# Where VectorE takes the first transposition and masked corner of the first solved tile

## The chip, the cores and the metric

The kernel runs as one program on the 8 cores of one Trainium2 chip. Each core holds the whole input and produces its own slice of 256 of the 2048 output rows; the recurrent part is computed by every core for the whole sequence. The metric is the device time in microseconds (us) of the slowest core. Each core has five engines with instruction streams of their own: TensorE (PE; its weight loads are listed as PEld), VectorE (DVE), ScalarE (ACT), GpSimd (POOL) and SyncE (SP), which issues most transfers. An engine works through its stream in order and waits on semaphores that the others raise.

## The reference

One layer of a streaming encoder. One combined projection feeds two groups of heads, a gated delta rule (GDN) and a latent attention (MLA); after them come an output projection, a gated feed-forward and a gated per-layer embedding.

```python
h = x @ w_in
q, k, v, z, b, a, c_q, c_kv, k_r = jnp.split(h, IN_SPLITS, axis=-1)
qkv = jax.nn.silu(causal_dwconv(jnp.concatenate([q, k, v], -1), conv_w))
...
# gated_delta_rule, per head and chunk
lower = jnp.where(tri_strict, jnp.einsum('nbhid,nbhjd->nbhij', k_beta, k) * decay, 0.0)
sol = lax.linalg.triangular_solve(lower + jnp.eye(CHUNK, dtype=f32), rhs,
                                  left_side=True, lower=True, unit_diagonal=True)
...
def step(state, xs):
    v_new = u_c - jnp.einsum('bhck,bhkv->bhcv', w_c, state)
    o = jnp.einsum('bhck,bhkv->bhcv', q_c, state) + jnp.einsum('bhij,bhjv->bhiv', attn_c, v_new)
    state = state * jnp.exp(gl)[..., None, None] + jnp.einsum('bhck,bhcv->bhkv', k_c, v_new)
```

The change lies in the triangular solve.

## The kernel before

The first stage, `prefix`, computes the combined projection and the delta rule together. The latent stages and the tail (output projection, feed-forward, embedding) follow one after another, with all engines meeting between stages.

**The projection** is 55 units (a block of 512 tokens times a 128-wide part of the weights), each of 8 pieces. A piece is three matmuls (L570 to L572), as inputs and weights are split into a high and a low part. Ahead of unit `n`, ScalarE makes `w_hi` (L800) and VectorE `w_lo` (L1026) from weights that were loaded. Once unit `n` is made, ScalarE copies it out of PSUM (`leave`, L815 to L817), VectorE runs a convolution of four instructions over it (L1040 once, L1043 three times), and ScalarE applies silu in groups (L840, L843). Weights `n` can be loaded once `w_lo(n - 2)` is made.

**The delta rule** works on 16 tiles of 128 tokens in steps. In step `r`, tile `r` is prepared (up to its matrix `L`), tile `r - 1` has its 16 by 16 diagonal blocks inverted by GpSimd (`substitute`, L353 to L363, between transfers through memory that SyncE issues) and is spread out into `U` by VectorE (`spread`, L1144), tile `n = r - 2` is solved, and tile `t = r - 3` advances the state. So the first solved tile, `n = 0`, is solved in step 2, in which no tile yet advances.

**Solving a tile** takes levels `l = 0, 1, 2`. At each level:
- TensorE's `s_z` multiplies `L` with a part of `U` (L657), for two pairs of heads;
- VectorE's `s_t` transposes `U` into `T` (L1156) and its `s_z` copies the product, masked by a corner pattern, into `Z` (L1165; L1168 at the last level);
- TensorE's `s_y` multiplies `T` and `Z` (L673; L675 at the last level);
- VectorE's `s_u` subtracts that from `U` (L1176; L1178 at the last level), and the next level begins.

**The order** is written out by hand. Each step has 12 points, and a plan (`projection_plan`) gives each point its share of projection pieces (`go_on(r, i)` on TensorE) and of the work beside them (`along(r, i)` on the other engines). Around the fixed points stand the delta rule's parts. By this plan, points 0 to 3 of step 2 give TensorE 7 pieces, which need no weights made in these points. They give ScalarE `leave(16)` and `w_hi(19)`, and VectorE only `w_lo(19)`, all at point 3. The convolution of unit 16 follows at point 4. The last point of step 1 gives VectorE the convolution of unit 15, and ScalarE the silus of units 13 to 15. Unit 19 is begun by TensorE at the last point of step 2.

On TensorE, `s_z(n, 0)` stands between points 0 and 1 for `n > 0` and after point 3 for `n = 0`; `s_y(n, 0)` follows point 3 in every step.

Of the kernel before, what the change touches and what calls it, by code (L numbers as in the profile page):

```python
# [87 lines left out]
def reached(eng, sem, count):  # L88

    if count > 0:  # L90
        eng.wait_ge(sem, count)
# [61 lines left out]
def prefix(nc, a, hT, tables, blocks_L, blocks_U, mix):  # L153
# [24 lines left out]
    with ExitStack() as ctx:  # L178
# [112 lines left out]
        def own(m):  # L291
            return m >= OWN_T0
# [26 lines left out]
        def twice(ap):  # L319
            return ap.unsqueeze(1).broadcast_to([P, 2, P])  # L320

        def right(ap, l):

            return ap.rearrange("p h (n two f) -> p h n two f", two=2, f=LEVELS[l])[:, :, :, 1, :]

        def packed_right(ap, l):
            return ap.rearrange("p h (n f) -> p h n f", f=LEVELS[l])

        def steps():

            for r in range(-1, LAST_STEP):
                m, e, n, t = (x if 0 <= x < TILES else None for x in (r, r - 1, r - 2, r - 3))
                yield r, m, e, n, t
# [31 lines left out]
        def masks(eng, m):  # L365

            eng.wait_ge(dec_done, m + 1)
            reached(eng, L_done, m)
            eng.tensor_tensor(dec[:, 0], dif[:, m % 2], each(below[:]), ALU.mult).then_inc(masked, 1)
            if own(m):  # L370
                reached(eng, attn_done, own_of(m))
                eng.tensor_tensor(dec[:, 1], dif[:, m % 2], each(upto[:]), ALU.mult).then_inc(masked_q, 1)
# [645 lines left out]
        def _(dve):  # L1018
# [27 lines left out]
            def along(r, i):  # L1046
                for kind, n, k in planned(r, i, "dve"):
                    if kind == "x":
                        x_low(n, k)
                    elif kind == "w":  # L1050
                        w_low(n)
                    else:
                        convolve(n)
                gates(r, i)
# [57 lines left out]
            def p_norms(m):  # L1112
                p_kdec(m)
                p_newton(m)
                p_factors(m)
# [21 lines left out]
            def spread(e):  # L1137

                shape = [P, HEADS, NB, BASE]
                if e == 0:  # L1140
                    dve.wait_ge(mask_sem, N_MASKS)
                dve.wait_ge(u_loaded[e % 2], 16 * (e // 2 + 1))
                reached(dve, tr_done, e - 1)
                dve.tensor_tensor(U[:, e % 2].rearrange("p h (r i) -> p h r i", i=BASE),  # L1144
                                  u_blk[:, e % 2].unsqueeze(2).broadcast_to(shape),
                                  diag[:].rearrange("p (r i) -> p r i", i=BASE).unsqueeze(1).broadcast_to(shape),
                                  ALU.mult).then_inc(u_done, 1)

            def s_t(n, l):

                if l == 0:
                    dve.wait_ge(u_done, n + 1)
                for g in range(2):
                    reached(dve, yp_done[g], STEPS_U * n + l)
                    reached(dve, u_step[g], STEPS_U * n + l)
                    dve.transpose(T[:, PAIR[g]], U[:, n % 2, PAIR[g]]).then_inc(t_made[g], 1)  # L1156

            def s_z(n, l):
                for g in range(2):
                    if l < NL:  # L1160
                        dve.wait_ge(zp_done[g], STEPS_U * n + l + 1)
                    else:
                        dve.wait_ge(t_made[g], STEPS_U * n + l + 1)
                    if l < NL:
                        op = dve.tensor_tensor(packed_right(Z[:, PAIR[g], 0:HALF], l), packed_right(solve_ps[g][:, 2:4, 0:HALF], l),  # L1165
                                               right(twice(corner[:, l]), l), ALU.mult)
                    else:
                        op = dve.tensor_copy(Z[0:HALF, PAIR[g], 0:HALF], solve_ps[g][0:HALF, 2:4, 0:HALF])  # L1168
                    op.then_inc(z_done[g], 1)

            def s_u(n, l):
                for g in range(2):
                    dve.wait_ge(yp_done[g], STEPS_U * n + l + 1)
                    if l < NL:
                        to = right(U[:, n % 2, PAIR[g]], l)
                        op = dve.tensor_tensor(to, to, packed_right(solve_ps[g][:, 0:2, 0:HALF], l), ALU.subtract)  # L1176
                    else:
                        op = dve.tensor_scalar(U[0:HALF, n % 2, PAIR[g], HALF:P], solve_ps[g][0:HALF, 0:2, 0:HALF], -1.0, None,  # L1178
                                               ALU.mult)
                    op.then_inc(u_step[g], 1)  # L1180

            def a_rhs(t):

                dve.wait_ge(ks_done, t + 1)
                dve.wait_ge(vb_done, t + 1)
                dve.wait_ge(made_done, 3 * (t + 1))
                reached(dve, tr_done, t)
                for h in range(HEADS):
                    op = dve.scalar_tensor_tensor(rhs[:, h], step_ps[:, h], made[:, t % VB_RING, 3, h:h + 1], vb[:, t % VB_RING, h],
                                                  ALU.mult, ALU.subtract)  # L1190
                op.then_inc(rhs_done, 1)

            def a_s(t):
                dve.wait_ge(kv_done, t + 1)
                dve.wait_ge(eg_done, t + 1)
                reached(dve, o_done, own_of(t))
                reached(dve, s_done, t)
                for h in range(HEADS):
                    op = dve.scalar_tensor_tensor(S[:, (t + 1) % 2, h], S[:, t % 2, h], eg_last[:, t % 4, h:h + 1], step_ps[:, h],
                                                  ALU.mult, ALU.add)  # L1200
                op.then_inc(s_done, 1)
# [16 lines left out]
            def a_gate(t):  # L1218
                dve.wait_ge(oT_done, own_of(t + 1))
                dve.wait_ge(z_done_sem, 1)  # L1220
                ts = slice(P * (t - OWN_T0), P * (t - OWN_T0 + 1))
                dve.scalar_tensor_tensor(mix[:, 0:HEADS, ts], b2[:], gnorm[:, 0:1], zT[:, :, ts], ALU.mult, ALU.mult).then_inc(mix_done, 1)
# [7 lines left out]
            for r, m, e, n, t in steps():  # L1230
                first, base, solve, advance = (x is not None for x in (m, e, n, t))
                if r == -1:
                    for i in range(POINTS):
                        along(r, i)
                    continue
                late = first and m > LATE
                if solve and n >= LATE:
                    spread(n)
                if advance:
                    a_rhs(t)  # L1240
                if solve and n > 0:
                    s_t(n, 0)
                    s_z(n, 0)
                along(r, 0)
                along(r, 1)
                if late:
                    p_norms(m)
                along(r, 2)
                if advance and t > 0 and own(t - 1):
                    a_gate(t - 1)  # L1250
                along(r, 3)
                if n == 0:
                    s_t(n, 0)
                    s_z(n, 0)
                if solve:
                    s_u(n, 0)
                    s_t(n, 1)
                if advance and t < TILES - 1:
                    a_s(t)
                along(r, 4)  # L1260
                if late:
                    masks(dve, m)
                along(r, 5)
                if solve:
                    s_z(n, 1)
                along(r, 6)
                if late:
                    p_lower(m)
                elif first:
                    p_norms(m)  # L1270
                along(r, 7)
                if solve:
                    s_u(n, 1)
                along(r, 8)
                along(r, 9)
                if solve:
                    s_z(n, 2)
                along(r, 10)
                if first and not late:
                    p_lower(m)  # L1280
                if solve:
                    s_u(n, 2)
                if base and e < LATE:
                    spread(e)
                if first and own(m):
                    p_attention(m)
                if advance and own(t):
                    a_norm(t)
                along(r, 11)
# [1211 lines left out]
```

## Time and profile before

| | |
|---|---|
| time, median of 3 runs | 1047.41 us (1046.78 to 1047.65) |
| time of the profiled execution | 1045.29 us |
| its span, first to last instruction of the slowest core (core 3) | 1043.6 us |
| spans of the 8 cores | 1033.9 to 1043.6 us |
| TensorE (PE) busy | 905.8 us, 87% |
| VectorE (DVE) busy | 637.7 us, 61% |
| ScalarE (ACT) busy | 482.1 us, 46% |
| GpSimd (POOL) busy | 275.4 us, 26% |
| mean granted TensorE clock, core 3 | 0.931 of full |

The time of an execution is 1.7 us more than its span; the profiled one was 2.1 us faster than the median. In the rows, a line such as L1165 is where the program issues an instruction, `out<-in` are the program's names, and a bracket at the end is how long the engine had been idle and what it had waited for.

### The profile page before, as it was taken

The numbers are of one execution on the slowest core, as the hardware profiler recorded it, in microseconds if no ns is written. First come the engines' busy times: TensorE is split into PE (matmuls) and PEld (weight loads), VectorE is DVE, ScalarE is ACT, GpSimd is POOL, SyncE is SP. The second block draws the span as 40 slices with busy tenths as digits, with TensorE's granted clock in tenths as the row PEclk, the third lists the DMA queues.
The fourth block names the chain that finished last, engine by engine and source line by source line (L and its number), as shares of the span: only waits on it lengthen the run. The fifth ranks groups of instructions, "written<-read, shape, count | busy, mean of one in ns | idle before, by whom it ended". The sixth has DMA issues, their size and how long they took to land. (4 is left out here: it accounts for less than half of the span.)

```text
span 1043.6 us, 15343 instructions; the slowest of 8 cores (1033.9 to 1043.6 us)
## 1 busy us (share of the span) xinstructions
PE 905.8 (87%) x5434; PEld 777.4 (74%) x5434; DVE 637.7 (61%) x1251; ACT 482.1 (46%) x1037; POOL 275.4 (26%) x572
## 2 busy tenths in 40 slices
PE   5997969989999999989935647889879899999986
PEld 4785758877877888878932535788868899998875
DVE  4783667657875787777536673444437855555473
ACT  4574535645555555664136352232334644444431
POOL 4800554264544555674301230000000000000001
PEclk9998979999999999989966767899989899999998
DMA  7336321612142222222017204000009555666601
GB/s 209 115 113 180 94 55 54 185 55 75 56 114 87 75 74 76 75 77 61 6 36 201 81 0 142 1 1 1 1 16 318 182 182 184 201 206 194 192 14 41
DMA packets 53947, 105.11 MB, mean 101 GB/s; under 512 B 22508, under 2 KB 23788, under 8 KB 53488
## 3 DMA queue, kind: packets, MB, share of 16 engines
q1 hardware_dynamic: 46672, 77.92, 24.2%
q10 hardware_dynamic: 7200, 26.22, 8.1%
q8 instruction: 44, 0.72, 0.3%
q14 instruction: 31, 0.25, 0.1%
HBM read 94.28 MB, written 9.83 MB: 100 GB/s over the span
## 5 line engine op out<-in xcount | busy, mean ns | idle before, releaser
L570 PE MATMUL pre_h<-pre_x_hi,pre_w_lo 128*128 128x512 f32 (+1 forms) x440 | 186.5, 424 | 19.7 <-DVE pre_w_lo L1026 9.1
L572 PE MATMUL pre_h<-pre_x_hi,pre_w_hi 128*128 128x512 f32 (+1 forms) x440 | 166.5, 378 | 0.0
L571 PE MATMUL pre_h<-pre_x_lo,pre_w_hi 128*128 128x512 f32 (+1 forms) x440 | 165.7, 377 | 0.0
L2303 DVE TENSOR_TENSOR tail_w_lo<-early_w_raw,tail_w_hi 128x1024 fp32r<-128x1024 f32 x84 | 101.5, 1222 | 61.5 <-ACT tail_w_hi L2222 61.5
L2222 ACT ACTIVATE tail_w_hi<-early_w_raw 128x1024 fp32r<-128x1024 f32 x84 | 87.5, 1055 | 59.0 <-PE tail_low_ps L2164 29.7
L570 PEld LDWEIGHTS pre_h<-pre_x_hi,pre_w_lo 128*128 128x128 f32 x440 | 85.8, 195 | 38.1 <-DVE pre_x_lo L1022 9.9
L1026 DVE TENSOR_TENSOR pre_w_lo<-pre_w_raw,pre_w_hi 128x1024 fp32r<-128x1024 f32 x55 | 73.2, 1332 | 59.5 <-ACT pre_w_hi L800 59.2
L2162 PE MATMUL tail_low_ps<-tail_xT_hi,tail_w_lo 128*128 128x256 f32 x352 | 100.7, 286 | 0.7 <-DVE tail_xT_lo L2356 0.7
L2163 PE MATMUL tail_low_ps<-tail_xT_lo,tail_w_hi 128*128 128x256 f32 x352 | 100.5, 286 | 0.0
L2164 PE MATMUL tail_low_ps<-tail_xT_hi,tail_w_hi 128*128 128x256 f32 x352 | 100.4, 285 | 0.0
L572 PEld LDWEIGHTS pre_h<-pre_x_hi,pre_w_hi 128*128 128x128 f32 x440 | 85.0, 193 | 15.8
L571 PEld LDWEIGHTS pre_h<-pre_x_lo,pre_w_hi 128*128 128x128 f32 x440 | 85.9, 195 | 14.4 <-issue 3.8
L1043 DVE SCALAR_TENSOR_TENSOR pre_conv<-pre_h_pad,pre_taps,pre_conv 128x512 f32<-128x512 f32 (+1 forms) x108 | 84.9, 786 | 3.8
L361 POOL TENSOR_TENSOR pre_part<-pre_blk,pre_inv 32x14 f32<-32x14 f32 (+6 forms) x224 | 80.9, 361 | 17.5
L363 POOL TENSOR_TENSOR pre_inv<-pre_inv,pre_part 32x14 f32<-32x14 f32 (+6 forms) x224 | 80.5, 359 | 17.5
L2109 POOL TENSOR_TENSOR tail_sig<-tail_sig,tail_y 128x512 f32<-128x512 f32 x2 | 3.3, 1679 | 255.6 <-DVE tail_sig L2414 255.6
L2162 PEld LDWEIGHTS tail_low_ps<-tail_xT_hi,tail_w_lo 128*128 128x128 f32 x352 | 68.5, 195 | 1.0 <-issue 1.0
L2163 PEld LDWEIGHTS tail_low_ps<-tail_xT_lo,tail_w_hi 128*128 128x128 f32 x352 | 68.5, 195 | 0.0
L2164 PEld LDWEIGHTS tail_low_ps<-tail_xT_hi,tail_w_hi 128*128 128x128 f32 x352 | 68.5, 195 | 0.0
L800 ACT ACTIVATE pre_w_hi<-pre_w_raw 128x1024 fp32r<-128x1024 f32 x55 | 58.0, 1057 | 6.0 <-DMA pre_w_raw<-w_in 6.0
L353 POOL TENSOR_TENSOR pre_inv<-pre_ident_b,pre_blk 32x256 f32<-32x256 f32 x16 | 15.9, 992 | 143.4 <-DMA pre_blk<-scratch_blocks_L 143.4
L1905 ACT ACTIVATE at_prob<-at_score_ps,at_top 128x512 f32<-128x512 f32 (+1 forms) x32 | 21.1, 673 | 57.0 <-DVE at_top L1948 57.0
(344 smaller groups left out, 2065.0 us busy)
## 6 DMA issues: line engine op xcount, KB each, us to landing
early_w_raw<-w_tail SPq DMA_DIRECT2D x84, 512.0 KB, 4.3
pre_w_raw<-w_in ACTq DMA_DIRECT2D x50, 512.0 KB, 3.9
pre_x_raw<-xT SPq DMA_DIRECT2D x32, 256.0 KB, 4.8
scratch_blocks_L<-pre_L SPq DMA_DIRECT2D x12, 256.0 KB, 2.2
pre_w_raw<-w_in SPq DMA_DIRECT2D x5, 512.0 KB, 5.0
scratch_hT<-pre_lat_out SPq DMA_DIRECT2D x8, 256.0 KB, 4.1
lat_kv<-scratch_hT SPq DMA_DIRECT2D x4, 512.0 KB, 7.6
tail_affine<-affine SPq DMA_DIRECT2D x2, 1024.0 KB, 9.3
```

What stands on the lines that cost most here:

```text
L361: eng.tensor_tensor(to, by, row, ALU.mult).then_inc(inv_step, 1)
L363: eng.tensor_tensor(rest, rest, to, ALU.subtract).then_inc(inv_step, 1)
L570: pe.matmul(acc, w_lo[:, slot, ws], x_hi[:, k, cols], start=(k == 0), stop=False)
L571: pe.matmul(acc, w_hi[:, slot, ws], x_lo[:, k, cols], start=False, stop=False)
L572: op = pe.matmul(acc, w_hi[:, slot, ws], x_hi[:, k, cols], start=False, stop=(k == KD - 1))
L1026: dve.tensor_tensor(w_lo[:, n % W_RING], w_raw[:, n % W_RAW], w_hi[:, n % W_RING].bitcast(F32), ALU.subtract).then_inc(w_lo_done, 1)
L1043: op = dve.scalar_tensor_tensor(to, src, tap, to, ALU.mult, ALU.add)
L2162: pe.matmul(to, w_lo[:, slot, ws], xT_hi[:, k], start=(k == 0), stop=False)
L2163: pe.matmul(to, w_hi[:, slot, ws], xT_lo[:, k], start=False, stop=False)
L2164: op = pe.matmul(to, w_hi[:, slot, ws], xT_hi[:, k], start=False, stop=(k == KD - 1))
L2222: act.activation(w_hi[:, u % RING], w_raw[:, u % RAW], ACT.Copy).then_inc(w_hi_done, 1)
L2303: dve.tensor_tensor(w_lo[:, u % RING], w_raw[:, u % RAW], w_hi[:, u % RING].bitcast(F32), ALU.subtract).then_inc(w_lo_done, 1)
```

## The change

VectorE's `s_t(0, 0)` and `s_z(0, 0)` move from after `along(2, 3)` to ahead of `along(2, 0)`, the place that they have in the steps of all other tiles. These are two transposes (L1156) and two masked copies (L1165). TensorE's stream, with its own special place for `s_z(0, 0)`, is not changed, and neither are the other engines' streams. No instruction is added or removed.

```diff
                 if advance:
                     a_rhs(t)
-                if solve and n > 0:
+                if solve:
                     s_t(n, 0)
                     s_z(n, 0)
                 along(r, 0)
...
                 along(r, 3)
-                if n == 0:
-                    s_t(n, 0)
-                    s_z(n, 0)
                 if solve:
                     s_u(n, 0)
                     s_t(n, 1)
```

## Rows read from the trace of the kernel before

**Rows 1.** Cores view: span and mean granted TensorE clock.
```profile
core 3: 1043.6 us, clock 0.931
```

**Rows 2.** Stretches of core 3: busy (instructions) of PE, PEld, DVE, ACT, POOL; clock, DMA.
```profile
130.00:150.00 20.00, 10.59 (x46) 9.06 (x46) 12.50 (x31) 6.09 (x20) 11.37 (x30) 0.66 0.15 43
```

**Rows 3.** Timeline of TensorE, core 3, step 2: start, duration, instruction, idle before.
```profile
129.41 0.40 PE L572 MATMUL pre_h<-pre_x_hi,pre_w_hi 128*128 128x512 f32 x1
132.74 1.97 PE L657 MATMUL pre_solve<-pre_U,pre_L 128*128 128x64 f32 x8 [2.93 <-DVE pre_U L1144]
141.38 1.97 PE L673 MATMUL pre_solve<-pre_Z,pre_T 128*128 128x64 f32 x8 [6.67 <-DVE pre_Z L1165]
...
147.04 0.40 PE L572 MATMUL pre_h<-pre_x_hi,pre_w_hi 128*128 128x512 f32 x1
147.27 1.00 PE L657 MATMUL pre_solve<-pre_U,pre_L 128*128 128x64 f32 x8
148.08 0.48 PE L570 MATMUL pre_h<-pre_x_hi,pre_w_lo 128*128 128x512 f32 x1
```

**Rows 4.** Timeline of VectorE, core 3, the same stretch.
```profile
133.12 2.33 DVE L1043 SCALAR_TENSOR_TENSOR pre_conv<-pre_h_pad,pre_taps,pre_conv 128x512 f32<-128x512 f32 x3
139.16 1.31 DVE L1026 TENSOR_TENSOR pre_w_lo<-pre_w_raw,pre_w_hi 128x1024 fp32r<-128x1024 f32 x1 [3.71 <-ACT pre_w_hi L800]
140.39 0.76 DVE L1156 STREAM_TRANSPOSE pre_T<-pre_U 128x256 f32<-128x256 f32 x2
141.08 0.44 DVE L1165 TENSOR_TENSOR pre_Z<-pre_solve,pre_corner 128x128 f32<-128x128 f32 x2
...
143.59 0.76 DVE L1156 STREAM_TRANSPOSE pre_T<-pre_U 128x256 f32<-128x256 f32 x2
...
144.76 2.33 DVE L1043 SCALAR_TENSOR_TENSOR pre_conv<-pre_h_pad,pre_taps,pre_conv 128x512 f32<-128x512 f32 x3
147.87 0.29 DVE L1165 TENSOR_TENSOR pre_Z<-pre_solve,pre_corner 128x128 f32<-128x128 f32 x1 [0.78 <-PE pre_solve L657]
```

**Rows 5.** Timeline of ScalarE, core 3, the same stretch.
```profile
135.49 0.63 ACT L840 ACTIVATE pre_kT<-pre_conv 128x512 f32<-128x512 f32 x1 [8.73 <-DVE pre_conv L1043]
...
138.07 1.06 ACT L800 ACTIVATE pre_w_hi<-pre_w_raw 128x1024 fp32r<-128x1024 f32 x1
```

**Rows 6.** Timeline of TensorE on cores 5 (first two) and 1 (last two).
```profile
144.63 1.97 PE L673 MATMUL pre_solve<-pre_Z,pre_T 128*128 128x64 f32 x8 [7.52 <-DVE pre_Z L1165]
150.13 1.00 PE L657 MATMUL pre_solve<-pre_U,pre_L 128*128 128x64 f32 x8
...
142.01 1.97 PE L673 MATMUL pre_solve<-pre_Z,pre_T 128*128 128x64 f32 x8 [7.44 <-DVE pre_Z L1165]
148.87 1.00 PE L657 MATMUL pre_solve<-pre_U,pre_L 128*128 128x64 f32 x8
```

**Rows 7.** Timeline of VectorE, core 3, the rest of step 2.
```profile
150.79 1.23 DVE L1026 TENSOR_TENSOR pre_w_lo<-pre_w_raw,pre_w_hi 128x1024 fp32r<-128x1024 f32 x1 [0.58 <-ACT pre_w_hi L800]
152.13 0.29 DVE L1176 TENSOR_TENSOR pre_U<-pre_U,pre_solve 128x128 f32<-128x128 f32 x1
...
152.78 1.38 DVE L1040 TENSOR_SCALAR pre_conv<-pre_h_pad,pre_taps 128x512 f32<-128x512 f32 x1
154.20 2.98 DVE L1043 SCALAR_TENSOR_TENSOR pre_conv<-pre_h_pad,pre_taps,pre_conv 128x512 f32<-128x512 f32 x3
...
158.84 0.46 DVE L1168 COPY pre_Z<-pre_solve 64x128 f32<-64x128 f32 x2
...
160.66 0.67 DVE L1144 TENSOR_TENSOR pre_U<-pre_u_blk,pre_diag 128x512 f32<-128x512 f32 x1
```

**Rows 8.** Timeline of TensorE, core 3, end of step 2.
```profile
159.31 0.68 PE L675 MATMUL pre_solve<-pre_Z,pre_T 64*64 64x64 f32 x8
```

**Rows 9.** Timeline of GpSimd and of SyncE's queue, core 3, step 2.
```profile
152.59 1.30 POOL L369 TENSOR_TENSOR pre_dec<-pre_dif,pre_below 128x512 f32<-128x512 f32 x1 [3.47 <-ACT pre_dif L918]
...
150.64 0.39 SPq L429 DMA_DIRECT2D pre_u_blk<-scratch_blocks_U  x1
```

## The prediction

> **What bounds the kernel now.** I read the view of the cores first: core 3 is the slowest [rows 1], but the others end within 10 us of it, so a gain must reach every core. Every core runs the step in question. The busy shares (87% for TensorE) say that TensorE leads most of the way; whether a place costs time is therefore whether TensorE stands still there, and whether its later work then moves forward. The view by stretches shows where it stands: from 130 to 150 us core 3 has only 10.59 us of TensorE work in 20 us, at a mean clock of 0.66 [rows 2]. The timeline of TensorE takes that stretch apart. Projection pieces end at 129.8; 2.93 us idle until VectorE has spread out `U`; the products of `s_z(0, 0)` from 132.74 to 134.7; then 6.67 us idle until VectorE's `Z`; and `s_y(0, 0)` at 141.38 [rows 3]. The second wait is the one that the change speaks to. Both products ran at the lower clock (1.97 us for eight matmuls that take 1.00 us at 147.27).
>
> What ended that wait is in the timeline of VectorE. It finished the convolution of unit 15 at 133.12 + 2.33 = 135.45, stood 3.71 us for ScalarE's `w_hi(19)`, made `w_lo(19)` from 139.16, and only then, at 140.39, took the two transposes and the two masked copies [rows 4]. ScalarE was late because the silu of unit 15 had waited for VectorE's convolution (135.49), and a table load and the copies of unit 16 stood between it and `w_hi(19)`, from 138.07 [rows 5]. So `T` and `Z`, whose inputs were there at 134.7, wait behind a weight that TensorE wants only when unit 19 begins, behind the last level of the solve, which starts at 159.31 [rows 8].
>
> **The change, part by part.** Nothing is added or removed; four VectorE instructions move ahead of a wait.
>
> *The early start.* VectorE is free at 135.45, after the products end at 134.7, so it does not wait for them. From the first transpose to TensorE's start was 141.38 - 140.39 = 0.99 us [rows 3, 4]. So `s_y(0, 0)` starts at 135.45 + 0.99 = 136.44 in place of 141.38: **4.94 us earlier**, and TensorE's second idle time falls from 6.67 to about 1.7 us.
>
> *What that does to VectorE's other work at this place.* The four instructions end at about 136.6, and `w_hi(19)` is not there until 139.1, so they lie wholly in the 3.71 us of idle time: `w_lo(19)` stays at 139.16. ScalarE's wait at this place is not touched. Without that cover the four would push `w_lo(19)` back by 1.1 us, with some 20 us to spare. No transfer moves with them: the next weight load waits for `w_lo(19)`, which stays.
>
> *The clock.* From the start of `s_y(0, 0)` to `s_z(0, 1)`, with four pieces between, took 147.27 - 141.38 = 5.89 us on core 3 [rows 3], 5.50 on core 5, 6.86 on core 1 [rows 6]; the lower clock was left at another place each time. At full clock it would be 0.81 (147.27 to 148.08) for the first products and 12 matmuls of 0.23 (147.04 to 147.27), 3.6 us. The lower end of the cost is 3.6, the upper 6.86. I take 6.2, the middle of cores 5 and 1, since TensorE again comes from half clock, only after a shorter pause. `s_z(0, 1)` then starts at 136.44 + 6.2 = 142.64 instead of 147.27, 4.6 us earlier; 4.0 at the upper end. At the lower end it would meet VectorE's `s_u(0, 0)`, which stays behind `w_lo(19)` and ends its first pair at about 140.7, so it starts at 140.8: 6.4 us earlier.
>
> *What is late next: VectorE.* `s_u(0, 0)` now starts at 140.39 and takes 0.65 (as 152.13 to 152.78 [rows 7]); `T` starts at 141.04; to the end of the convolution behind it is 147.09 - 143.59 = 3.50 [rows 4], so `Z` for level 1 starts at 144.54 instead of 147.87. The product that it needs is there at 142.64 + 0.6. That is only 3.3 us earlier, but TensorE's `s_y(0, 1)` (now about 146.9) still finds it made. Before, the copies took 0.65 and the norms behind them 1.69, up to 150.21, where the 0.58 us of idle time ahead of 150.79 began; now they end at 144.54 + 2.34 = 146.9. `w_hi(20)`, which ended that idle time and follows TensorE, is there at about 150.8 - 4.6 = 146.2. So `w_lo(20)` starts at 146.9 instead of 150.79, **3.9 us earlier**, and `s_u(0, 1)` with it. From there to level 2's `Z` were 158.84 - 152.13 = 6.71 us [rows 7]. TensorE had almost no slack at its end (`Z` at 158.84, products at 159.31 [rows 7, 8]). If these 6.71 us stay, the whole gains 3.9 us less a few tenths of slack that TensorE no longer has; that is, 3.9 to 4.1.
>
> They need not stay. The convolution's first instruction there took 1.38 us and its other three 2.98; for unit 16 the three took 2.33, and the first lay between the transposes' end, near 144.3, and 144.76, so about 0.5 [rows 4, 7]. The long one ran from 152.78 to 154.16 beside GpSimd's 1.30 us instruction of 152.59 [rows 9]. GpSimd's own work ahead of it ended at 152.59 - 3.47 = 149.1 and doesn't move, so that instruction can't start before 149.1, while the convolution starts at about 148.8: its first instruction is through before GpSimd comes. That gives back up to 0.9 us, and TensorE's 4.6 us pass through whole.
>
> The trace bears out a rule here. The Trainium skill (GPSIMD Engine Reference, section 8, Key points) says that GpSimd shares its access to SBUF with VectorE, and that they get in each other's way when VectorE runs in its two-port mode or reads two SBUF inputs. By that rule the other three instructions, with two inputs each, now lie beneath GpSimd's, so that the 0.9 us could be lost again in them and the sum would be 3.9; by the row, where three of them took 0.65 us more in all, about 4.5.
>
> *The sum.* TensorE is 3.9 to 4.6 us ahead at level 2 of tile 0; I take 4.4. From there everything in step 3 hangs on engines that moved by about as much. The one chain that doesn't move is GpSimd's inversion for tile 1 with its transfers: the last was issued at 150.64 [rows 9], 10 us before VectorE used what it brings, at 160.66 [rows 7]. With 4.4 us less there are still 5.6 us between the transfer's issue and its use. Later waits are each relative to work of the same steps, and no transfer runs on a timetable of its own, so I expect the lead to reach the end. Against the profiled execution: span 1043.6 - 4.4 = 1039.2, time 1045.29 - 4.4 = 1040.9. That execution was 2.1 us faster than the median, so on the median of the runs shown it is 1047.41 - 4.4 = **1043.0 us**.
>
> **The rivals.**
>
> *A larger gain.* If the clock returns at once because the pause shrinks, `s_z(0, 1)` is up to 6.4 us earlier, and VectorE's later work, no longer slowed, is what holds it: 3.9 + 0.9 + 0.65 = 5.5 us. Time 1041.9. For it: the pause is a quarter of before. Against it: TensorE came out of a pause of 2.93 us with products at half clock.
>
> *No change.* The lead is lost at a later wait whose releaser did not move. For it: TensorE waits again in the next steps, among others for transposed blocks that come through GpSimd and memory. Against it: what does not move has 5.6 us left, as above, and every later release starts from a matmul or a VectorE instruction that moved. Time 1047.4, or 1045.4 if half is lost.
>
> *Slower: VectorE held at the step's front.* In its new place `Z` has VectorE wait for TensorE's `s_z(0, 0)`, which TensorE has only after point 3, behind seven pieces and a set of transposes. Queued behind that wait are `w_lo(19)`, the convolution of unit 16 and everything after, and behind these ScalarE's silus and TensorE's unit 19. It decides when the products end later than 139.16 less the 0.44 us of the copies, 138.7; they end at 134.7, with 4.0 us to spare, as TensorE had done the seven pieces by 129.8 and waits for VectorE itself [rows 3, 4]. Each us beyond costs a us on VectorE. To end slower by 2.1 us the products would have to come some 6 us or more after their time. Only a late spread of `U` could do that; then 1049.5 to 1051.
>
> *The change doesn't do what it says.* If `Z` were late for the product and not for its place, nothing would move. The rows exclude it: the product was there 6.4 us before the copy began, and nothing else that the four instructions read changed in that time.
>
> **How the numbers follow.** The forecast with its sizes (3.5 to 5.2 us of gain) has 0.70, the larger gain 0.12, half lost 0.06, no change 0.08, slower 0.04. What a measurement of this kernel tells from no change is about 0.2%, 2.1 us. Half lost (2.0) lies on that bound; I count a part of it as faster. That gives faster 0.85, same 0.11, slower 0.04. The range leaves out no change and slower and takes in the bounds of the clock and the collision: from 3.9 less the 0.9 us by which the three runs shown differ and less the 0.4 us of slack that TensorE used to have, 2.6, up to the 6.4 us at which `s_z(0, 1)` meets VectorE; 1041.0 to 1044.8.
>
> **What the profile after would show.** `T` at about 135.5 on VectorE right behind unit 15's convolution; TensorE's idle before L673 near 1.7 us; `w_lo(19)` where it was, but with under 3 us of idle before it; `s_u(0, 0)` right behind it; `w_lo(20)` about 3.9 us earlier; the second convolution's first instruction near 0.5 us; TensorE's level 2 products near 155; and the same lead at the stage's end. It would be wrong if a VectorE wait of over 3 us stood before L1165 at the step's front, if `w_lo(19)` moved back, or if later waits of TensorE grew by what this one lost.

## The result: 0.44% faster, and the profile after

| | before | changed |
|---|---|---|
| time, median of 6 runs | 1047.1 us | 1043.71 us |
| ratio to before | | 0.9956, 95% interval 0.9937 to 0.9974 |
| span of the profiled execution | 1043.6 us (core 3) | 1042.3 us (core 7) |
| mean of its 8 cores' spans | 1039.3 us | 1036.0 us |

One of the changed kernel's six executions, 1062.79 us, ran with a granted clock of 0.885 to 0.898 on cores 0 to 3, where the other cores had 0.93 or more, and the ratio and the mean spans below leave out such executions. The ratio makes 4.6 us (2.7 to 6.6), against 4.4 forecast; with an interval this wide, that the two are 0.2 us apart says little. A single execution says less still: each core's span varies by some us from one to the next, and the time is that of the slowest. So the places are compared from one point, the start of VectorE's spread of `U` for tile 0 at the end of its step 1 (L1144, 132.00 on core 3 in the kernel before), and averaged over the 8 cores. "The mark" below is the start of level 2's products on TensorE (L675) after that spread.

| us after the spread of `U`, mean of 8 cores | before | changed |
|---|---|---|
| TensorE, first products of level 0, L657 | 0.75 | 0.75 |
| TensorE, `s_y(0, 0)`, L673 | 9.34 | 4.36 |
| VectorE, `w_lo(19)`, L1026 | 7.16 | 7.16 |
| TensorE, `s_z(0, 1)`, L657 | 15.39 | 10.82 |
| VectorE, `w_lo(20)`, L1026 | 18.91 | 14.46 |
| TensorE, level 2's products, L675 (the mark) | 27.43 | 23.45 |

Now the slowest core's profile. First the view of the cores, as [rows 1], and the stretch of [rows 2]: TensorE has 15.09 us of work between 130 and 150 us on core 7, where core 3 had 10.59, and a mean clock of 0.83 instead of 0.66.

```profile
core 7: 1042.3 us, clock 0.936
```
```profile
130.00:150.00 20.00, 15.09 (x71) 12.54 (x71) 15.86 (x38) 9.71 (x30) 12.34 (x29) 0.83 0.21 62
```

TensorE's timeline on core 7, which answers to [rows 3] and [rows 8]:

```profile
132.40 1.10 PE L657 MATMUL pre_solve<-pre_U,pre_L 128*128 128x64 f32 x8 [2.99 <-DVE pre_U L1144]
136.01 1.97 PE L673 MATMUL pre_solve<-pre_Z,pre_T 128*128 128x64 f32 x8 [2.51 <-DVE pre_Z L1165]
...
142.16 1.00 PE L657 MATMUL pre_solve<-pre_U,pre_L 128*128 128x64 f32 x8
...
155.11 0.67 PE L675 MATMUL pre_solve<-pre_Z,pre_T 64*64 64x64 f32 x8 [0.84 <-DVE pre_Z L1168]
```

The wait ahead of L673 is 2.51 us; on core 3 it is 1.65, where it was 6.67. (On cores 0, 2 and 7 the first products ran at the full clock, in 1.10 us, and on the other five in 1.97; so the wait behind them differs, but L673 starts 4.36 us after the spread on all eight.) Behind it a wait has appeared that the kernel before did not have: 0.84 us ahead of L675 (0.29 to 0.84 on the eight cores). VectorE's timeline on core 7, which answers to [rows 4] and [rows 7], shows why.

```profile
131.65 0.69 DVE L1144 TENSOR_TENSOR pre_U<-pre_u_blk,pre_diag 128x512 f32<-128x512 f32 x1 [1.03 <-DMA pre_u_blk<-scratch_blocks_U]
...
132.78 2.32 DVE L1043 SCALAR_TENSOR_TENSOR pre_conv<-pre_h_pad,pre_taps,pre_conv 128x512 f32<-128x512 f32 x3
135.02 0.76 DVE L1156 STREAM_TRANSPOSE pre_T<-pre_U 128x256 f32<-128x256 f32 x2
135.71 0.45 DVE L1165 TENSOR_TENSOR pre_Z<-pre_solve,pre_corner 128x128 f32<-128x128 f32 x2
138.81 1.26 DVE L1026 TENSOR_TENSOR pre_w_lo<-pre_w_raw,pre_w_hi 128x1024 fp32r<-128x1024 f32 x1 [2.65 <-ACT pre_w_hi L800]
139.99 0.47 DVE L1176 TENSOR_TENSOR pre_U<-pre_U,pre_solve 128x128 f32<-128x128 f32 x2
...
147.76 0.48 DVE L1040 TENSOR_SCALAR pre_conv<-pre_h_pad,pre_taps 128x512 f32<-128x512 f32 x1
148.27 2.33 DVE L1043 SCALAR_TENSOR_TENSOR pre_conv<-pre_h_pad,pre_taps,pre_conv 128x512 f32<-128x512 f32 x3
150.84 2.37 DVE L1064 TENSOR_TENSOR pre_soft<-pre_ba,pre_bias 128x16 f32<-128x16 f32 x1 [0.24 <-ACT pre_ba L872]
...
154.79 0.47 DVE L1168 COPY pre_Z<-pre_solve 64x128 f32<-64x128 f32 x2
```

The four moved instructions lie in the idle time ahead of `w_lo(19)`, which shrank from 3.71 to 2.65 us while `w_lo(19)` stayed 7.16 us behind the spread on every core. The convolution of unit 17 is no longer slowed (0.48 and 2.33 us). But L1064, an addition of 16 columns that took 0.17 us before, takes 2.37. (The expectations below call this instruction L1061.) It ends at 153.21. GpSimd's timeline, the next fence, has two instructions that run from 150.93 to 153.18.

```profile
146.43 1.14 POOL L363 TENSOR_TENSOR pre_inv<-pre_inv,pre_part 32x44 f32<-32x44 f32 x1
...
149.99 0.69 POOL L361 TENSOR_TENSOR pre_part<-pre_blk,pre_inv 32x14 f32<-32x14 f32 x1
150.75 0.21 POOL L363 TENSOR_TENSOR pre_inv<-pre_inv,pre_part 32x14 f32<-32x14 f32 x1
150.93 1.25 POOL L369 TENSOR_TENSOR pre_dec<-pre_dif,pre_below 128x512 f32<-128x512 f32 x1
152.15 1.03 POOL L536 TENSOR_TENSOR pre_cums<-pre_upto,pre_scal 128x512 f32<-128x512 f32 x1
```

The same shows on every core. On six L1064 is held, for 2.00 to 2.37 us; on cores 4 and 6 it is the last of the convolution's instructions, which the next fence shows for core 4 (three in 4.39 us instead of 2.33, up to 152.2, and GpSimd's pair ends at 151.7).

```profile
147.82 4.39 DVE L1043 SCALAR_TENSOR_TENSOR pre_conv<-pre_h_pad,pre_taps,pre_conv 128x512 f32<-128x512 f32 x3
```

And GpSimd's pair came later than forecast, because its inversion for tile 1 had become longer. From its first instruction to its last, it took 12.8 us before and 15.0 to 15.5 in the changed kernel, on all eight cores. Its instructions of 0.3 us take about 0.7 where VectorE runs a convolution, and 1.13 beside a `w_lo`. Before, one convolution and one `w_lo` lay beside the inversion; now two of each do, as VectorE's work moved forward onto it.

### The profile page after: what moved, and what is told of

Same layout as the page of the kernel before. It is cut to its first block and busy times, and to the rows that moved or that the text cites. A ratio compares the mean times of both kernels' runs of the same rounds, so it can differ in the third digit from the quotient of the medians.

```text
span 1042.3 us, 15343 instructions; the slowest of 8 cores (1031.5 to 1042.3 us)
## 1 busy us (share of the span) xinstructions
PE 906.9 (87%) x5434; PEld 778.2 (75%) x5434; DVE 638.3 (61%) x1251; ACT 482.0 (46%) x1037; POOL 276.7 (27%) x572
## 5 line engine op out<-in xcount | busy, mean ns | idle before, releaser
L1026 DVE TENSOR_TENSOR pre_w_lo<-pre_w_raw,pre_w_hi 128x1024 fp32r<-128x1024 f32 x55 | 74.1, 1350 | 55.2 <-ACT pre_w_hi L800 55.0
L361 POOL TENSOR_TENSOR pre_part<-pre_blk,pre_inv 32x14 f32<-32x14 f32 (+6 forms) x224 | 86.8, 387 | 17.6
L1043 DVE SCALAR_TENSOR_TENSOR pre_conv<-pre_h_pad,pre_taps,pre_conv 128x512 f32<-128x512 f32 (+1 forms) x108 | 81.8, 757 | 3.8
L363 POOL TENSOR_TENSOR pre_inv<-pre_inv,pre_part 32x14 f32<-32x14 f32 (+6 forms) x224 | 76.3, 340 | 17.5
```

Source lines behind the costliest of these rows:

```text
L361: eng.tensor_tensor(to, by, row, ALU.mult).then_inc(inv_step, 1)
L363: eng.tensor_tensor(rest, rest, to, ALU.subtract).then_inc(inv_step, 1)
L1026: dve.tensor_tensor(w_lo[:, n % W_RING], w_raw[:, n % W_RAW], w_hi[:, n % W_RING].bitcast(F32), ALU.subtract).then_inc(w_lo_done, 1)
L1043: op = dve.scalar_tensor_tensor(to, src, tap, to, ALU.mult, ALU.add)
```

## Experiments

Each was timed beside the kernel before on the same chip, except the last, of which there is one execution. "Mark" is read from one profile of each kernel; two profiles of the change differ by 0.4 us in it. "Mean span" is the mean over the cores and over the executions of one kernel that enter its ratio (5 to 11 of each, 16 to 26 of the kernel before), less that of the kernel before on the same chip; it is steadier than the time of the slowest core. An average of 10 such executions has a standard error of 0.3 to 0.5 us.

| kernel | ratio, 95% interval | mark | mean span |
|---|---|---|---|
| before | 1 | 27.43 | 0 |
| the change, again | 0.9962 (0.9945 to 0.9979) | 23.09 | -4.8 |
| old place, `w_lo(19)` behind | 0.9965 (0.9949 to 0.9980) | 23.30 | -4.3 |
| change, GpSimd's L536 later | 0.9947 (0.9925 to 0.9968) | 22.83 | -5.1 |
| change, pieces first | 0.9960 (0.9940 to 0.9981) | 23.55 | -3.8 |
| change, mask on VectorE | 0.9950 (0.9932 to 0.9967) | 22.73 | -4.3 |
| all together | 0.9956 (0.9935 to 0.9978) | 20.28 | -5.2 |
| change, products late | 0.9986 (0.9968 to 1.0003) | 25.74 | -1.0 |
| change, level 1 first | 0.9974 (0.9955 to 0.9993) | 25.76 | -1.6 |
| before, mask on VectorE | 1.0002 (0.9982 to 1.0022) | 27.49 | +0.9 |
| before, transposes alone early | | 26.67 | |

**The change again.**

> The changed kernel again, as the mark for the other runs of this chip. In all: from tile 0's first product on TensorE (L657) to the first product of level 2 (L675), mean over the 8 cores, 22.7 us (26.7 in the kernel before); time 4 us below the kernel before, between 3 and 5.5. If the gain were an accident of one chip, the time would be within 2 us of before.

It came about as forecast: the stretch is 22.35 us, and the ratio makes 4.0 us. On three cores L1064 came just ahead of GpSimd's pair and was not held. There it was the instruction behind it, L1066, for 1.56 to 1.63 us instead of 0.17, until the pair had ended (at 153.26 on core 7, whose VectorE is shown). There `Z` was still made before TensorE came to L675, which did not wait.

```profile
151.66 1.63 DVE L1066 SCALAR_TENSOR_TENSOR pre_soft<-pre_soft 128x16 f32<-128x16 f32 x1 [0.88 <-ACT pre_ba L880]
```

On these three the stretch from the first L657 to the first L675 is 21.65 to 21.69 us, and 22.50 to 22.97 on the five others. Two things make up the difference. From `s_z(0, 1)` to L675 TensorE took 12.03 to 12.05 us on the cores of the kernel before, 12.1 to 12.2 on the three, and 12.4 to 12.9 on the five, where the held instruction made it wait; the rest is that its clock came back sooner after L673 on the three.

**The old place, with the weight moved instead.**

```diff
 # DVE, from the kernel before; along(2, 3) leaves w_lo(19) out
                 if solve:
                     s_u(n, 0)
                     s_t(n, 1)
+                if n == 0:
+                    w_low(19)
```

> The kernel before, with the transposition and masked corner left at point 3, but w_lo(19) put behind them, behind the first subtraction and the next transposition. If what cost the time was the wait for ScalarE's w_hi(19), TensorE's wait before the first L673 falls from 6.7 or 7.5 to between 1.6 and 2.5 us as with the change, and the time is that of the change to 1 us. If the place at the step's front matters by itself, the wait and the time stay as before. w_lo(19) itself moves back by under 1 us, which I expect to cost nothing.

TensorE's wait fell to 1.64 to 2.51 us, its L673 stood at 4.36 us after the spread as with the change, and the mark at 23.30. So what the change removes is the wait for ScalarE's `w_hi(19)` ahead of `Z`; where in the step the corner stands does not matter by itself.

**The transposes alone.**

```diff
 # DVE, from the kernel before
-                if solve and n > 0:
+                if solve:
                     s_t(n, 0)
+                if solve and n > 0:
                     s_z(n, 0)
...
                 if n == 0:
-                    s_t(n, 0)
                     s_z(n, 0)
```

> The kernel before with only the two transposes (L1156) moved ahead; the masked corner stays behind w_lo(19). If it is the order behind w_lo(19) that holds TensorE, the first L673 comes earlier by the 0.69 us of the transposes alone: 8.6 to 8.7 us after the spread of U instead of 9.3 to 9.4, where the full change gives 4.36. One look; its time can't tell 0.7 us.

L673 came at 8.65 us, to the hundredth what 0.69 us less than 9.34 makes. The two copies behind `w_lo(19)` hold TensorE as the four did.

**GpSimd's second instruction later.**

```diff
                 reached(pool, turned_done, m)
+                if m == 3:
+                    pool.wait_ge(u_step[1], 3)
```

> The changed kernel, with GpSimd's product for tile 3 (L536, 1.03 us) made to wait until tile 0 is solved, so that only its mask of 1.25 us runs beside VectorE. In the changed kernel one VectorE instruction lasted exactly until both had ended (L1061 of 2.0 to 2.4 us instead of 0.17, or the convolution's three instructions of 4.39 instead of 2.33). If GpSimd's pair holds VectorE, the held instruction is 1.0 us shorter, and TensorE's wait before the first L675 (0.3 to 0.8 us) is gone: 22.1 to 22.3 us from the first L657 to the first L675, 0.5 us less than with the change, which the time alone hardly shows. If VectorE's long instruction has another cause, it stays at 2.0 us and the stretch at 22.7.

The held instruction is now no longer than GpSimd's mask alone: 1.00 to 1.30 us on four cores (core 3 below, GpSimd's mask first; the lines are shifted by two, so L1066 is the L1064 of the changed kernel), and 3.40 us for the convolution's three on three cores. On the last core it was the instruction behind, for 0.63 us.

```profile
150.81 1.26 POOL L369 TENSOR_TENSOR pre_dec<-pre_dif,pre_below 128x512 f32<-128x512 f32 x1
```
```profile
150.81 1.29 DVE L1066 TENSOR_TENSOR pre_soft<-pre_ba,pre_bias 128x16 f32<-128x16 f32 x1 [0.33 <-ACT pre_ba L874]
```

TensorE's wait ahead of L675 is gone on all cores, and from `s_z(0, 1)` to L675 it takes 12.04 us again, where the change had 12.63 and 12.46 in its two profiles. That difference is clear. The one in the whole stretch from L657, 22.08 us and so 0.27 to 0.62 less than with the change, is about what the two profiles of the change differ by.

**The mask on VectorE, in the changed kernel and in the kernel before.**

```diff
 # GpSimd
-                    if m <= LATE:
+                    if m <= LATE and m != 2:
                         masks(pool, m)
 # DVE, ahead of p_lower(m); L536 later as in the experiment above
+                if m == 2:
+                    masks(dve, m)
```

> The changed kernel with GpSimd out of VectorE's way in this step: its product for tile 3 waits as in the run before, and tile 2's mask is made by VectorE itself, ahead of its L, so behind the last copies into Z. If GpSimd's two instructions are what held VectorE, its instruction L1061 lasts 0.2 us and the convolution's three 2.33 us on every core, and TensorE alone sets the first L675: 21.6 to 22.0 us from the first L657 (22.35 and 22.70 with the change), as on the cores of the run of the change where nothing was held. If something else held it, an instruction of 2 us remains. The mask costs VectorE about 0.7 us behind that mark, where TensorE has slack. Time 0 to 1 us below the change.

> The kernel before (VectorE's first corner still at point 3) with GpSimd out of VectorE's way as in the run that gave tile 2's mask to VectorE. There the convolution of unit 17 took 1.38 and 2.98 us instead of 0.48 and 2.33, yet TensorE did not wait at the first L675. If TensorE is what sets the step's end in the kernel before, the convolution becomes 1.5 us shorter and the mark from the spread of U to the first L675 stays at 27.4 us, the time within 1 us of the kernel before. If VectorE sets it there too, the mark falls by 1 to 1.5 us.

None of these VectorE instructions is held any more in either: L1064's duration is 0.17 or 0.18 us and the convolution takes 2.33 on all cores. In the changed kernel the mark falls to 22.73, L657 to L675 to 21.98, and `s_z(0, 1)` to L675 to 12.04. In the kernel before, the convolution of unit 17 is 1.5 us shorter and the mark does not move: 27.49, ratio 1.0002. The collision cost nothing as long as TensorE came later than VectorE; the change made it cost something by moving TensorE forward. In time the changed kernel's gain from it (0.4 to 0.7 us at the mark) is too small to be told.

**TensorE's pieces first.**

```diff
 # PE
                 if n == 0:
+                    go_on(r, 4)
+                    go_on(r, 5)
                     s_z(n, 0)
                 if solve:
                     s_y(n, 0)
...
-                go_on(r, 4)
-                go_on(r, 5)
+                if n != 0:
+                    go_on(r, 4)
+                    go_on(r, 5)
```

> The changed kernel, with the four pieces of points 4 and 5 moved on TensorE from behind s_y(0, 0) to ahead of s_z(0, 0), where TensorE waits 3 us for U. TensorE's first wait falls to under 0.5 us and its clock stays full longer. If VectorE's stream behind w_lo(19) is the limit of step 2, as the 3.99 us against 4.98 of the two marks say, the pieces' 3 us don't come through: the stretch from the spread of U to the first L675 shrinks by less than 0.5 us and the time stays within 1 us of the change. If TensorE is the limit, the time falls by a further 2 to 3 us.

TensorE's 3 us wait for `U` shrank to 0 to 0.9, and `s_z(0, 1)` came at 8.63 us instead of 10.8. At the mark nothing of that is left (23.55). VectorE, with `w_lo(19)` at its 7.16 us and a full stream behind it, sets the end of step 2 as soon as TensorE is any earlier; on every core that stream still has an instruction held for some 2 us in it, and no run has the pieces first without that and with `w_lo(19)` in its place.

**VectorE made to wait at the front, in two ways.** One makes TensorE's first products late, as in the rival that ended slower; the other lets VectorE take level 1's `Z` ahead of `w_lo(19)`, with TensorE's pieces where they are.

```diff
 # products late, PE
                 if n == 0:
+                    for i in range(4, 8):
+                        go_on(r, i)
                     s_z(n, 0)
...
 # level 1 first, DVE; along(2, 3) leaves w_lo(19) out
                 if solve:
                     s_u(n, 0)
                     s_t(n, 1)
+                if n == 0:
+                    s_z(n, 1)
+                    w_low(19)
```

(points 4 to 7, and the later `s_z(0, 1)`, are then left out at their old places)

> The rival that ends slower, brought about: the changed kernel with the eight pieces' worth of points 4 to 7 ahead of s_z(0, 0) on TensorE, which has to wait there for ScalarE's copy of unit 16, so that the products come some 5 us later than with the change. VectorE, with the masked corner at the step's front, should stand before L1165 for over 4 us with w_lo(19) and the convolution of unit 16 behind it, and w_lo(19) should start 1 to 2 us later than with the change. By the rival the first L675 then comes 1.5 to 2.5 us later after the spread of U than with the change (about 25 us), and most of the gain is gone: time within 2.5 us of the kernel before. If a wait at the front costs nothing, the mark stays below 23.6 us.

> The changed kernel with VectorE's level 0 and level 1 of Z ahead of w_lo(19), but TensorE's pieces left where they are, between level 0 and level 1. VectorE must then wait for TensorE's second set of products, 11 us after the spread of U, with w_lo(19), the convolution of unit 16 and all after them behind it. If a VectorE wait ahead of other work costs its length downstream, w_lo(19) moves back by over 3 us, and the first L675 comes 2 to 3 us later than with the change (25.5 to 26.5 us after the spread of U); time 2 to 3 us above the change. If VectorE has slack there, the mark stays at 23.5 us.

VectorE's timelines, core 7 of each, products late first:

```profile
145.04 0.29 DVE L1170 TENSOR_TENSOR pre_Z<-pre_solve,pre_corner 128x128 f32<-128x128 f32 x1 [5.83 <-PE pre_solve L657]
...
145.69 1.30 DVE L1031 TENSOR_TENSOR pre_w_lo<-pre_w_raw,pre_w_hi 128x1024 fp32r<-128x1024 f32 x1
```
```profile
142.89 0.29 DVE L1166 TENSOR_TENSOR pre_Z<-pre_solve,pre_corner 128x128 f32<-128x128 f32 x1 [4.07 <-PE pre_solve L657]
```

VectorE stood 5.83 and 4.07 us with the weight and the convolution queued behind. With the products late, `w_lo(19)` started 145.69 - 135.08 = 10.6 us after the spread, 3.4 later than with the change, where I had expected 1 to 2: points 4 to 7 hold seven pieces, and on TensorE the sixth, which begins unit 18, waited 5.28 us for ScalarE's copy of unit 16, and the products came at 8.97 instead of 0.75 us. Both marks are near 25.75 us, 2.3 to 2.7 later than with the change, and in both most of the gain is gone, though neither is slower than the kernel before. So the rival's mechanism is real and its price was right in kind; in the change itself the products came 4.0 us before the point from which it decides.

**All together:** pieces first, mask on VectorE, L536 later, and level 1 first.

> All together, on the changed kernel: TensorE's four pieces ahead of the first products, VectorE's whole level 0 and level 1 of Z ahead of w_lo(19), and GpSimd out of VectorE's way. With the pieces first, TensorE has level 1's products soon, so VectorE waits little. If VectorE's stream is the limit of step 2, its second w_lo starts about 1.5 us earlier and no instruction is held: from the spread of U to the first L675 about 20 us (23.1 to 23.5 with the change), time some 3 us below the change, 7 to 8 below the kernel before. If TensorE or the transfers of tile 1's blocks are the limit, the mark is at 22 to 23 us and the time within 1 us of the change.

The mark was as expected, 20.28 us, but the time was not: of those 3 us only little came through (mean span 0.4 us less than with the change, 0.9 less than with the mask on VectorE; neither can be told apart). Some 0.8 us go behind the mark to the mask that VectorE now makes itself, ahead of tile 1's spread. The next wait is in VectorE's timeline on core 7, and SyncE's queue says what it waited for:

```profile
157.91 0.69 DVE L1150 TENSOR_TENSOR pre_U<-pre_u_blk,pre_diag 128x512 f32<-128x512 f32 x1 [1.42 <-DMA pre_u_blk<-scratch_blocks_U]
```
```profile
154.62 0.39 SPq L429 DMA_DIRECT2D pre_u_blk<-scratch_blocks_U  x1
```

Four cores waited 1.4 to 1.6 us there for tile 1's inverted blocks, the other four not at all. With the mask on VectorE, one core had already waited 1.61 us. The spread of tile 1 came 28.79 us after that of tile 0 in the kernel before, 24.59 with the change (its second profile), 23.94 with the mask on VectorE, and 23.37 here. GpSimd's inversion, whose last transfer is issued 20.6 to 20.8 us after the spread in each of the last three, is the next limit on the cores that wait. Why the others have their blocks in time, with the same issue, the runs do not show. I know of no version here that is measurably better than the change.

## Why the prediction was right, and the step that missed

**The wait (right).** `s_y(0, 0)` was to be 4.94 us earlier and is 4.98. `w_lo(19)` did not move. The cause is shown from two sides: moving the weight behind does the same as moving the corner ahead, and moving only the transposes gives their 0.69 us.

**The clock (right).** From L673 to `s_z(0, 1)` I took 6.2 us; the mean is 10.82 - 4.36 = 6.46 (6.1 to 6.8 by core; 6.27 in the second profile), where it was 6.06 before. TensorE came out of the shorter pause at half clock too, L673 taking 1.97 us on every core. `s_z(0, 1)` is 4.57 us earlier (4.76 in the second profile), forecast 4.6. That excludes the rival of the larger gain.

**VectorE behind `w_lo(19)` (right in kind, off in size).** `w_lo(20)` was to be 3.9 us earlier and is 4.45; the pairs of copies and subtractions take 0.4 instead of 0.65 us when they need not wait for TensorE between.

**The step that failed** is "GpSimd's own work ahead of it ended at 149.1 and doesn't move", and with it "that gives back up to 0.9 us, and TensorE's 4.6 us pass through whole". The inversion ended 16.9 us after the spread before and 19.2 after, as VectorE's work now lay beside it. Its pair of instructions so missed the convolution's first instruction, as forecast, but held another VectorE instruction for 2.0 to 2.4 us, more than the 1.5 us of before. TensorE had to wait for it ahead of L675, and of its lead of 4.57 us at `s_z(0, 1)` it lost 0.6 (0.4 in the second profile). The lead at the mark was thus 3.99 us (4.34 in the second profile), at or near the lower end of the forecast's 3.9 to 4.6, not 4.6. With the collision removed nothing was lost behind `s_z(0, 1)`, and it was 4.70. The rule of the Trainium skill (GPSIMD Engine Reference, section 8, Key points), by which VectorE's instructions with two SBUF inputs and GpSimd's get in each other's way, had given 3.9, and was the better guide to where a loss would come: every VectorE instruction of the changed kernel that was held (L1043, L1064, L1066) has two inputs in SBUF. But it was to be the convolution's three instructions, and those were held on two cores of eight only. That the lead came so near to 3.9 is also partly luck: `w_lo(20)` was 0.55 us earlier than that sum had it, and the held instruction took VectorE about 0.4 us more than the collision of before did.

**The later slack (too large).** I left 5.6 us between the issue of tile 1's last transfer and its use. In the changed kernel they are 24.9 - 20.7 = 4.3 us (3.9 in its second profile), as the transfer is issued 2.3 us later. That was still enough for the change, and not for the version with everything together. The rival of no change named this chain as what could take the lead back; the five cores that waited, in two other versions, had their blocks 3.0 to 3.8 us after the issue, and in the change's second profile three cores used theirs 3.05 us after it, without a wait. Little slack is left.

**The rest of the way.** The lead of 4 us, as far as the spans can tell, reached the end: the mean spans are 3.3 us lower in the first pair of profiles and 4.8 in the repeated runs. That it is the same lead is argued from the marks and from seven kernels: where the mark moved by 1.7 us (products late, level 1 first) or 3.9 to 4.7, the mean span moved by 1.0 and 1.6, or by 3.8 to 5.1. No run shows it step by step, and the version with everything together, 7.15 us ahead at the mark and 5.2 in the mean span, does not keep its lead.

## What to carry to other kernels

An instruction whose inputs are ready but which stands behind a wait for something else is worth its own slack on the next engine; look for the engine that waits, then for what its releaser had been waiting for. Before counting a gain whole, ask which engine was just behind: here, of 5 us, TensorE kept 4.6 to 4.8 through its pieces at half clock, VectorE's held instruction took back another 0.4 to 0.6, and a collision that had cost nothing began to cost when the other engine moved forward. Work that "does not move" can still become longer when other work is moved beside it.

## What the runs showed of the hardware that I had not expected

- A small VectorE instruction waits out GpSimd's whole: an addition of 128x16 elements took 2.00 to 2.37 us instead of 0.17, until both GpSimd instructions (1.25 and 1.03 us) beside it had ended, and 0.63 to 1.30 us with one of them gone. Which small instruction it was differed from core to core, by which came next once GpSimd's pair had begun.
- It goes both ways: GpSimd's 0.3 us instructions on 32 partitions took about 0.7 beside VectorE's convolution and 1.13 beside its `w_lo`, and a chain of 29 of them went from 12.8 to 15.1 us.
